# An mLSTM state without its zero blocks, and its products with the queries on two halves of TensorE's rows

## What was changed

The state loses the axis with the zero blocks: `[P, 2, 2, DV + 1]` becomes `[P, 2, DV + 1]`. The state's part of a pair of heads becomes two matmuls of 64 rows and 129 columns, on the two halves of the rows, where it was one of 128 rows and 258 columns. The head on the upper half writes bank `ps[2]`, that on the lower half `ps[3]`; before, a pair shared a bank. The state's update is one operation on 128 partitions for a pair, where it was two on 64. `heads` reads the numerators and their normalisers at the new places, with as many operations as before.

```diff
-        Cst = sb("Cst", [P, 2, 2, DV + 1])
+        Cst = sb("Cst", [P, 2, DV + 1])
...
                 for b in range(2):
-                    ins = tt(st[:, 112 + 2 * b:114 + 2 * b], num[b][:, :, DV], cols[:, 0, j, 2 * b:2 * b + 2], ALU.max)
+                    ins = tt(st[:, 112 + b:116:2], num[b][:, :, DV], cols[:, 0, j, b:HM:2], ALU.max)
...
                 for h in range(HM):
-                    ins = eng.scalar_tensor_tensor(om4[:, h, :], num[h // 2][:, h % 2, 0:DV], st[:, 112 + h:113 + h], om4[:, h, :], ALU.mult, ALU.mult)
+                    ins = eng.scalar_tensor_tensor(om4[:, h, :], num[h % 2][:, h // 2, 0:DV], st[:, 112 + h:113 + h], om4[:, h, :], ALU.mult, ALU.mult)
...
                 for i in range(2):
                     at = 116 + 2 * (j % 2) + i
-                    for par in range(2):
-                        rs = slice(par * DK, (par + 1) * DK)
-                        ins = eng.scalar_tensor_tensor(Cst[rs, i, par, :], Cst[rs, i, par, :], st[rs, at:at + 1], ps[6][rs, i * (DV + 1):(i + 1) * (DV + 1)], ALU.mult, ALU.add)
+                    ins = eng.scalar_tensor_tensor(Cst[:, i, :], Cst[:, i, :], st[:, at:at + 1], ps[6][:, i * (DV + 1):(i + 1) * (DV + 1)], ALU.mult, ALU.add)
...
                 for i in range(2):
-                    both_heads = ps[2 + i][:, 0:2 * (DV + 1)]
-                    eng.matmul(both_heads, qI[:, i, :], Cst[:, i, :, :].rearrange("p g e -> p (g e)"), start=True, stop=False)
+                    out = [ps[2 + par][:, i * (DV + 1):(i + 1) * (DV + 1)] for par in range(2)]
                     for par in range(2):
-                        out = ps[2 + i][:, par * (DV + 1):(par + 1) * (DV + 1)]
-                        ins = eng.matmul(out, ST[:, 2 * i + par, :], vm[:, j, 2 * i + par, :], start=False, stop=(par == 1))
+                        rs = slice(par * DK, (par + 1) * DK)
+                        eng.matmul(out[par], qI[rs, i, :], Cst[rs, i, :], start=True, stop=False)
+                    for par in range(2):
+                        ins = eng.matmul(out[par], ST[:, 2 * i + par, :], vm[:, j, 2 * i + par, :], start=False, stop=True)
```

More of the change, by code:

```diff
@@ L809, in _ @@
                 for par in range(2):
-                    rowsp = Cst[par * DK:(par + 1) * DK, :, par, :]
+                    rowsp = Cst[par * DK:(par + 1) * DK, :, :]
                     pool.dma_start(C_prompt[0, 0].rearrange("(i g) d e -> g d i e", g=2)[par], rowsp[:, :, 0:DV]).then_inc(fin_out.sem, 16)
@@ L1976, in heads @@
                 for b in range(2):
-                    ins = eng.scalar_tensor_tensor(st[:, 112 + 2 * b:114 + 2 * b], num[b][:, :, DV], -1.0, st[:, 112 + 2 * b:114 + 2 * b], ALU.mult, ALU.max)
+                    ins = eng.scalar_tensor_tensor(st[:, 112 + b:116:2], num[b][:, :, DV], -1.0, st[:, 112 + b:116:2], ALU.mult, ALU.max)
                 ins.then_inc(vec.sem, 1)
```

## The computation

```python
def mlstm_chunk(carry, inp):
    C, n, m = carry
    q, k, v, ig, lf = inp
    ...
    S = jnp.einsum('bhtd,bhsd->bhts', q, k) * D
    num = inter[..., None] * jnp.einsum('bhtd,bhde->bhte', q, C) + jnp.einsum('bhts,bhse->bhte', S, v)
    den = inter * jnp.einsum('bhtd,bhd->bht', q, n) + S.sum(axis=-1)
    h = num / jnp.maximum(jnp.abs(den), jnp.exp(-m_t))[..., None]
    ...
    C_new = decay[..., None, None] * C + jnp.einsum('bhs,bhsd,bhse->bhde', w, k, v)
    n_new = decay[..., None] * n + jnp.einsum('bhs,bhsd->bhd', w, k)
    return (C_new, n_new, m_new), h
```

## The kernel as it stood

| | |
|---|---|
| time, median of 3 runs | 2329.32 us (2328.99 to 2330.38) |
| the profiled execution | 2329.08 us, span 2327.3 us, mean granted clock 0.993 |
| PE busy | 2275.8 us, 98% |
| PEld busy | 2002.6 us, 86% |
| DVE busy | 1673.3 us, 72% |
| ACT busy | 1167.4 us, 50% |
| chain that ended last | PE 86%, DVE 8%, ACT 4%, issue 1% |

### One profiled run, no edit

The page is one execution under the profiler, slowest core; times in us unless marked ns, Lnnn a source line. Parts: engine busy times, 40 slices in busy tenths (PEclk is TensorE's granted clock), DMA queues, the critical chain, the costliest instruction groups (busy, mean ns, idle before and its releaser), DMA issues.

```text
span 2327.3 us, 37075 instructions
## 1 busy us (share of the span) xinstructions
PE 2275.8 (98%) x14142; PEld 2002.6 (86%) x14142; DVE 1673.3 (72%) x3613; ACT 1167.4 (50%) x2366; POOL 94.1 (4%) x161
## 2 busy tenths in 40 slices
PE   9999999999999999999999999999999999999998
PEld 8877899888887898898998788899888778989886
DVE  4588877777378877777457887777756788777775
ACT  4565554445375644445355564454535646444433
POOL 2000000000000000000000210000110000000000
PEclk9999999999999999999999999999999999999999
DMA  6212333324511233234521232333444112322222
GB/s 198 82 46 81 100 100 109 95 96 157 165 57 55 74 108 97 95 107 140 159 82 37 69 98 95 100 100 109 154 123 136 47 53 80 100 82 89 85 82 77
DMA packets 176652, 227.92 MB, mean 98 GB/s; under 512 B 15507, under 2 KB 126708, under 8 KB 176460
## 3 DMA queue, kind: packets, MB, share of 16 engines
q1 hardware_dynamic: 162636, 192.63, 26.5%
q10 hardware_dynamic: 6448, 19.40, 2.3%
q0 software_dynamic: 7392, 13.52, 2.1%
HBM read 214.13 MB, written 12.60 MB: 97 GB/s over the span
## 4 chain that ended last, share of the span: by engine, by line
PE 86%; DVE 8%; ACT 4%; issue 1%; DMA 0%; ACTq 0%; DVEq 0%
PE ps L2486 18%; PE ps L2488 17%; PE ps L2487 17%; PE ps L3000 8%; PE ps L3001 8%; PE ps L2999 8%; PE ps L2497 2%; DVE a_lo L1477 1%; ACT wide L878 1%; DVE wide L1911 1%; DVE w_lo L1438 1%; PE ps L2620 1%; PE ps L2611 1%; ACT wide L1110 1%; PE ps L2680 1%
## 5 line engine op out<-in xcount | busy, mean ns | idle before, releaser
L2486 PE MATMUL ps<-w_hi,u_all 128*128 128x512 f32 x1024 | 403.1, 394 | 1.5 <-DVE w_lo L1438 1.5
L2488 PE MATMUL ps<-w_hi,u_all 128*128 128x512 f32 x1024 | 404.2, 395 | 0.0
L2487 PE MATMUL ps<-w_lo,u_all 128*128 128x512 f32 x1024 | 400.2, 391 | 0.0
L875 ACT ACTIVATE w_hi<-PT 128x512 fp32r<-128x512 f32 x224 | 128.9, 622 | 340.5 <-PE ps L2488 236.9
L1477 DVE TENSOR_TENSOR x<-x,ps 128x512 f32<-128x512 f32 (+1 forms) x288 | 196.5, 685 | 135.8 <-PE ps L2488 118.1
L2486 PE MATMUL ps<-w_hi,a_hi 128*128 128x290 f32 (+1 forms) x768 | 264.6, 345 | 9.3 <-DVE om L2046 6.4
L3000 PE MATMUL ps<-a_lo,w_hi 128*128 128x256 f32 (+1 forms) x896 | 255.8, 285 | 0.0
L3001 PE MATMUL ps<-a_hi,w_lo 128*128 128x256 f32 (+1 forms) x896 | 255.2, 285 | 0.0
L2999 PE MATMUL ps<-a_hi,w_hi 128*128 128x256 f32 (+1 forms) x896 | 255.2, 285 | 0.0
L2487 PE MATMUL ps<-w_lo,a_hi 128*128 128x290 f32 (+1 forms) x768 | 254.7, 332 | 0.0
L2488 PE MATMUL ps<-w_hi,a_lo 128*128 128x290 f32 (+1 forms) x768 | 254.4, 331 | 0.0
(11 more groups left out here) (426 smaller groups left out, 4957.4 us busy)
## 6 DMA issues: line engine op xcount, KB each, us to landing
w_raw<-in_w_up_dram SPq DMA_DIRECT2D x128, 512.0 KB, 3.9
w_raw<-in_w_down_dram SPq DMA_DIRECT2D x128, 512.0 KB, 3.5
w_raw<-in_w_out_dram SPq DMA_DIRECT2D x32, 512.0 KB, 3.5
w_raw<-in_w_in_dram SPq DMA_DIRECT2D x24, 580.0 KB, 4.7
w_raw<-in_w_in_dram SPq DMA_DIRECT2D x22, 512.0 KB, 3.7
w_raw<-in_w_in_dram SPq DMA_DIRECT2D x32, 256.0 KB, 3.0
x<-in_x_prompt_dram ACTq DMA_DIRECT2D x9, 512.0 KB, 6.0
bias<-bias_rows POOLq DMA_DIRECT2D x32, 128.0 KB, 3.4
```

The lines of the kernel that those rows point to most:

```text
L875: eng.activation(form_at(w_hi_all, u, f), form_src(q, u, name), ACT.Copy).then_inc(f_high.sem, 1)
L2486: eng.matmul(out, lh, rh, start=(k == ks[0]), stop=False)
L2487: eng.matmul(out, lh, rl, start=False, stop=False)
L2488: ins = eng.matmul(out, ll, rh, start=False, stop=(k == last))
```

## Forecast, written ahead of the run

The prediction took TensorE to bound the mLSTM stretches. It summed 3.5 us from overlapping halves and 2 us from VectorE's update to 5.5 us off, less a little for later waits: 2324.3 us, range 2320.5 to 2328.7.

## Timing with the edit

Run time stayed within half a per cent, up by 0.16%.

The kernel after takes 2333.73 us (median of 20 runs, 2329.06 to 2338.82) against 2330.38 us (median of 20 runs, 2328.5 to 2331.79): a ratio of 1.0016, 95% interval 1.001 to 1.0022. It is slower by 3.35 us, 0.16%.

The account below looks back on a forecast made before the run.

Parts of the forecast that it names:

- What bounds the stretch: mLSTM stretches: TensorE bounds them, waits running from matmul to matmul; VectorE is off the chain until a quarter's last chunk is done.
- The sum's first term: State's products on TensorE: overlapping halves take one slot of 0.11 us off each pair, 3.5 us over 16 chunks.
- The shorter update on VectorE: State's update, two operations instead of four: 0.5 us saved behind each quarter's last chunk, 2 us in all.
- The other side: TensorE's half/full row changes, twice a pair: 0.1 us each, 6.4 us lost, about 2330.2 us; slower by over 0.2%: 0.05.

## Review

### Why the prediction was wrong

The change made the kernel 3.35 us slower, 0.16%, because TensorE pays about 0.2 us each time it goes from full-row to half-row products or back, and the change puts four such changes into each of the 16 chunks. The forecast was 2324.3 us, 5 us less than the 2329.32 us that it started from; the measured 2333.73 us lies outside its range of 2320.5 to 2328.7 us.

- **What bounds the stretch.** The prediction said that TensorE bounds the mLSTM and that every gain or loss of the numerators counts. That held: 0.37 us more in each chunk's numerators (2.44 against 2.07 us from the turned keys to the next chunk's first product) makes 5.9 us on TensorE, and it shows in the time. That VectorE is off the path until a quarter's last chunk is done held but for two of the 16 chunks: there TensorE waited ahead of its numerators in the kernel before, 0.2 and 0.4 us, in the longer case for scores that VectorE formed behind the update, and the shorter update took these waits away.
- **The sum's first term, 3.5 us gained: the step that failed.** It read the eight half-row records of the scores, 0.65 us, as six slots of 0.11 us, so that two halves would overlap only at one place, and it put the changes of rows at nothing. In fact the two halves overlap fully: their records start 0.007 us apart, and one pair of records starts 0.11 us behind the other. Four pairs are 0.45 us of the 0.65 us, and the other 0.20 us was the price of changing rows. The state's products themselves became 7 us cheaper (32 pairs of heads x 0.22 us), and 64 changes at about 0.2 us took 13 us: 0.09 us in the step to the first record behind the change and 0.10 us in that record's own step. 13 less 7 is the 6 us of the trace. The Trainium skill, "TensorEngine Tiling (Array Packing)", section Key Properties, says that changing the tiling mode drains TensorE. The trace agrees in that the step into the first record of the other kind grows from 0.11 to 0.20 us; the drain itself shows in no row.
- **The shorter update on VectorE, 2 us gained.** The mechanism was right. An update of 128 partitions took 0.342 us where one of 64 took 0.348 us, and behind the first quarter's last chunk the next row was started 0.49 us sooner; four times that is 2 us, an estimate. With the 0.6 us of the two waits it accounts for the time: 5.9 lost, 2.6 won, 3.3 us. With the update alone put back on halves the kernel took 2341.82 us, 7.0 us more than the kernel after run beside it. More than half of that goes with its lower granted clock (0.990 against 0.993); among executions of equal clock the update is worth 3.1 to 3.2 us.
- **The other side.** The prediction named this very mechanism as its strongest rival, at 0.1 us for a change, but left it out of the sum; a slowdown of over 0.2% had a chance of 5%. The price is twice that, and with it the term alone outweighs what overlap and update save. The measured 0.16% lies in the prediction's middle class, within 0.2%, to which it gave 0.45, but its sum doesn't lead there.

Two runs hold the cause down. With the products of each head on all 128 rows again, over zero blocks, but order, banks and number of products kept as after, the kernel took 2330.20 us, the time of before (ratio 0.9997, interval 0.9988 to 1.0006), and every record stepped by 0.11 us. With all four half-row products of a chunk ahead of its four score products, two changes a chunk instead of four, it took 2326.97 us, 7.8 us below the kernel after run beside it and 0.19% below the kernel before (interval 0.09% to 0.28%); among executions of equal clock it is 2.3 to 2.7 us below the kernel before. There the change pays: the changes eat what the overlap saves on TensorE (2.05 us a chunk against 2.07), and by the traces most of what is left is VectorE's shorter update; no run shows that part by itself.

### What to carry to other kernels

Half-row products on the two halves do run side by side at full speed, but each change, to them or back, costs about as much as two records of 129 columns. So they pay only in long runs: group all of them before the first full-row product. Here there and back cost 0.4 us and each overlapped pair of records saved 0.11 us, so four pairs in a row about break even, and with four pairs in a row TensorE did (2.05 against 2.07 us). A group of small products is to be priced with the step into it and the step out of it, also in the step of the untouched product behind it. Where a kernel has such products already, their neighbours show the price before anything is changed: behind the half-row scores of the kernel before, the first product of the projection took 0.33 us to the next, the others 0.22 to 0.24 us. When a measured group is shorter than its serial sum, write down the starts of its records before deciding how they overlap: two readings of one sum (0.65 us) differed here in sign.

### What the runs showed of the hardware

- Changing between 64-row and 128-row products: the first record starts 0.20 us behind its predecessor instead of 0.11 us, and the next start follows after 0.21 us instead of 0.11 us (from one pair to the next too). It is the same in both directions, and it doesn't depend on whether the product adds onto the bank just written: with four half-row products first, each region was written well before, and the steps stayed 0.20 and 0.21 us. Before a product of 512 columns the price in its own step is the same, 0.33 us instead of 0.22 to 0.24 us. At a change the weight load starts together with its product, where in the kernel before it started 0.22 us ahead.
- That the two halves' records start 0.007 us apart agrees with the Trainium skill, "TensorE: Matmul & The Clock Gate", Part 3, which has small products on different row groups run at once.
- The kernels of one form spread by the granted clock. Of the 20 runs of the kernel after, four lie at 2329.1 to 2329.9 us with a mean clock of 0.995, two at 2331.6 to 2331.8 us with 0.994, ten at 2332.2 to 2336.0 us with 0.993 or 0.992, and four at 2338.2 to 2338.8 us with 0.990. In one of the stretches the windows of the kernel after show the clock at its lower level, 1.2 GHz of 2.4, for most of 3.5 us, after a stretch in which TensorE had been busy 15.65 of 19 us (columns: window, length, busy time and count of PE, PEld, DVE, ACT, POOL, clock, DMA share, GB/s):

```profile
212.00:231.00 19.00, 15.65 (x103) 13.65 (x102) 16.91 (x34) 10.68 (x18) 0.00 (x0) 1.00 0.18 56
231.00:234.50 3.50, 3.50 (x19) 3.50 (x19) 3.50 (x4) 0.89 (x2) 0.00 (x0) 0.53 0.30 86
```

The kernel before had much the same load there (15.39 of 19 us) and kept 1.00; its own falls lie elsewhere.
